# Four pieces of x written to DRAM behind earlier slots of the context projection

**Profiler page.** The page is one execution under the profiler, slowest core; times in us unless marked ns, Lnnn a source line. Parts: engine busy times, 40 slices in busy tenths (PEclk is TensorE's granted clock), DMA queues, the critical chain, the costliest instruction groups (busy, mean ns, idle before and its releaser), DMA issues.

```text
span 1635.6 us, 23380 instructions
## 1 busy us (share of the span) xinstructions
PE 1611.0 (98%) x8612; PEld 1385.9 (85%) x8612; DVE 1361.8 (83%) x1812; ACT 918.5 (56%) x1389; POOL 157.0 (10%) x221
## 2 busy tenths in 40 slices
PE   9999999999999999999999999999999999999996
PEld 8888888888888888888878888888887879999985
DVE  7998888989888879888986898887987978767676
ACT  6468564445576654656854566676443474445432
POOL 1100000001100000011111110010101101110000
PEclk9999999999999999999999999999999999999998
DMA  9975555668855655889977964445889968887662
GB/s 328 322 246 174 181 174 189 211 210 299 281 168 179 189 186 181 293 282 364 356 266 243 318 210 130 141 142 193 315 251 351 335 208 292 276 266 258 249 196 108
DMA packets 114316, 390.95 MB, mean 239 GB/s; under 512 B 18384, under 2 KB 19296, under 8 KB 112832
## 3 DMA queue, kind: packets, MB, share of 16 engines
q1 hardware_dynamic: 76100, 271.09, 47.8%
q0 software_dynamic: 27824, 101.18, 20.0%
q10 hardware_dynamic: 10286, 17.25, 3.1%
HBM read 383.19 MB, written 4.19 MB: 237 GB/s over the span
## 4 chain that ended last, share of the span: by engine, by line
PE 87%; DVE 5%; DMA 3%; ACT 3%; issue 2%; SPq 0%; ACTq 0%; DVEq 0%
PE L L400 20%; PE L L407 20%; PE L L401 20%; PE L L446 4%; PE L L442 4%; PE L L440 4%; DMA stage<-in_w_stream 2%; PE TP L548 2%; PE AB L2721 2%; DVE macc L751 1%; DVE wl L342 1%; PE TP L2445 1%; PE AB L2655 1%; PE AB L2737 1%; ACT wh L321 1%
## 5 line engine op out<-in xcount | busy, mean ns | idle before, releaser
L321 ACT ACTIVATE wh<-stage 128x1024 fp32r<-128x1024 f32 x504 | 530.1, 1057 | 429.1 <-DMA stage<-in_w_stream 165.8
L342 DVE TENSOR_TENSOR wl<-stage,wh 128x1024 fp32r<-128x1024 f32 x504 | 613.5, 1222 | 166.5 <-ACT wh L321 164.0
L400 PE MATMUL L<-wh,xth 128*128 128x512 f32 (+1 forms) x1692 | 673.0, 398 | 4.1 <-ACT wh L321 1.5
L401 PE MATMUL L<-wh,xtl 128*128 128x512 f32 (+1 forms) x1692 | 658.9, 389 | 0.0
L407 PE MATMUL L<-wl,xth 128*128 128x512 f32 (+1 forms) x1692 | 453.7, 389 | 1.1 <-DVE wl L342 1.1
L400 PEld LDWEIGHTS L<-wh,xth 128*128 128x128 f32 x1692 | 318.5, 188 | 67.3 <-ACT wh L321 2.4
L407 PEld LDWEIGHTS L<-wl,xth 128*128 128x128 f32 x1692 | 317.4, 188 | 67.4 <-DVE wl L342 1.9
L401 PEld LDWEIGHTS L<-wh,xtl 128*128 128x128 f32 x1692 | 318.5, 188 | 60.3
L751 DVE SCALAR_TENSOR_TENSOR macc<-mstage,scols,macc 128x1024 f32<-128x1024 f32 x240 | 307.2, 1281 | 10.4 <-DMA mstage<-in_w_mod 10.0
L829 POOL DMA_DIRECT2D mstage<-in_w_mod x192 | 138.9, 724 | 1209.4 <-DVE macc L751 1003.7
L440 PE MATMUL L<-xth,wh 128*128 128x256 f32 x512 | 125.8, 283 | 0.0
(11 more groups left out here) (301 smaller groups left out, 1525.0 us busy)
## 6 DMA issues: line engine op xcount, KB each, us to landing
stage<-in_w_stream SPq DMA_DIRECT2D x504, 512.0 KB, 4.7
mstage<-in_w_mod POOLq DMA_DIRECT2D x192, 512.0 KB, 6.4
arena<-in_ctx ACTq DMA_DIRECT2D x1, 2048.0 KB, 9.6
x_kept<-X ACTq DMA_DIRECT2D x4, 512.0 KB, 9.1
X<-x_kept ACTq DMA_DIRECT2D x1, 2048.0 KB, 11.0
arena<-in_b_ada ACTq DMA_DIRECT2D x2, 1024.0 KB, 10.1
arena<-in_ln_g ACTq DMA_DIRECT2D x2, 1024.0 KB, 9.1
X<-in_x SPq DMA_DIRECT2D x3, 512.0 KB, 8.5
```

The source lines that it names most:

```text
L321: nc.scalar.activation(wh[:, s % SPLITS].rearrange("p a b -> p (a b)"), stage[:, s % RING, :], ACT.Copy).then_inc(hi_ready, 1)
L342: nc.vector.tensor_tensor(wl[:, s % SPLITS].rearrange("p a b -> p (a b)"), stage[:, s % RING, :], wh[:, s % SPLITS].rearrange("p a b -> p ...
L400: nc.tensor.matmul(dst[:, t, 0:width], xh, w, start=start and k == 0, stop=False, skip_group_check=True)
L401: nc.tensor.matmul(dst[:, t, 0:width], xl, w, start=False, stop=False, skip_group_check=True)
```

**Starting point.**

| | us |
|---|---|
| three timed runs | 1637.98, 1640.15, 1640.41 |
| profiled execution, its own time | 1637.46 |
| its span in the trace | 1635.6 |
| TensorE busy | 1611.0 (98%) |
| VectorE busy | 1361.8 (83%) |
| ScalarE busy | 918.5 (56%) |
| GpSimd busy | 157.0 (10%) |

**Reference program.**

```
for l in range(DEPTH):
    h = rmsnorm(x, attn_norm_g[l]);  proj = h @ w_in[l]; ...
    x = x + jnp.concatenate([ya, yb], axis=-1) @ w_out[l]
return rmsnorm(x, final_norm_g)
```

**Patch.** The four writes are issued at other places of ScalarE's list, two slots apart: behind the split of slots 15, 17, 19 and 21. The first is preceded by a wait for X's last value. The wait of the gate weights at n = 20 for the same value stays. Nothing else is touched; `evac_kv(0)` waits for the same four landings.

```diff
-                if n in (24, 28, 32):
-                    keep_x((n - 24) // 4)
+                if n in (15, 17, 19, 21):
+                    if n == 15:
+                        act.wait_ge(once("x_final"), 2)
+                    keep_x((n - 15) // 2)
                 if n >= 28:
                     turn_modulated(n - 28, 1)
...
                     act.dma_start(pa[:, 0:256], A["tri"]).then_inc(once("tri"), 16)
-                    keep_x(3)
```

**Outcome.** The edit hardly moved the run time (+0.25%).

The changed kernel takes 1642.73 us (median of 12 runs, 1641.05 to 1644.51), the kernel before 1638.45 us beside it (12 runs, 1636.10 to 1640.88). The ratio is 1.0025 with a 95% interval of 1.0017 to 1.0033, so 4.1 us slower, between 2.8 and 5.4. The forecast was 4.0 us more, and the time lies in its range. The profiled execution of the changed kernel has a span of 1640.4 us, 4.8 us more than before. Lines behind the change stand one lower in its rows.

What follows compares the result with a forecast made beforehand. TensorE bounds the kernel, its wait here ending a line of loads on full DMA engines; 2.7 + 0.5 + 0.9 - 0.13 = 4.0 us, so 1640.15 + 4.0 = 1644.2 us (rounded up), 8 in 10 within 1639.6 to 1647.4.

Steps and rivals of the forecast that it cites:

- The sum: Traffic of the four writes less one saved issue makes the chain of loads and splits at 758 us 4.0 us later.
- Piece 0: First write, issued at 723.4 us, partly into idle DMA time: bounds 0 and 1.35 us, taken at 0.5.
- Pieces 1 and 2: Second and third writes, issued at 731.0 and 737.6 us, wholly in the full DMA stretch: 2.7 us together.
- piece 3: Fourth write, issued at 742.2 us behind the gate weights, served around 754 to 758: bounds 0 and 1.35, taken at 0.9.
- a piece's price: Where the DMA share is 1, each write puts weights and modulation units behind it off by up to 1.35 us.
- the wait and the issues: On ScalarE, the new wait has 2.3 us to spare and the four issues lie in idle time: no cost.
- The upper end of 2.7 us: Second and third writes counted in full, as VectorE's in-order list lets a late modulation unit hold up the split.
- The lower bound of 2.0 us: Each write's cost split half and half between the weights' and the modulation's queue: four writes delay the stream 2.0 us.
- The late gate weights: Rival, 12%: gate weights behind three writes on ScalarE's queue come late, 2 to 4 us on top, 1646 to 1648 us.
- The half microsecond before slots 23 to 25: TensorE's lead of about 3 us falls short of the later slots 23 and 24, a wait of about 0.5 us.
- The wait for xtl: TensorE's wait of 0.9 us before the transposes of 771 us becomes 4 to 4.5 us, near 775 us.
- The room before 731 us: DMA engines have 3.2 us idle in 720 to 731 us, but only 1.2 us in 725 to 730.

Runs made afterwards that it cites:

- e4: The changed kernel with each of the four early writes cut to 16 columns of 16 partitions, 2 KB; ratio to the kernel before 0.9993.
- e6: The kernel before with its first write of x moved from behind slot 24 to behind slot 21; ratio to the kernel before 1.0002.
- e8: The kernel before with its four writes two slots apart, behind slots 24, 26, 28 and 30; ratio to the kernel before 1.0000.
- e11: The kernel before run once more, unchanged, for a second profile; slot 26 at 25.9 us and the stretch 55.5 us.
- e10: The changed kernel with the gate weights issued behind slot 15, ahead of the first write of x; ratio to the kernel before 1.0001.
- e9: The changed kernel with 14 dummy products on TensorE before the transposes that wait; ratio to the kernel before 1.0031.
- e7: The kernel before with the gate weights issued behind slot 15 instead of slot 20, writes as before; ratio to the kernel before 0.9981.
- e1: The kernel before with one write moved early, behind slot 15, the others at their old places; ratio to the kernel before 1.0007.
- e2: The kernel before with two writes early, behind slots 15 and 17, the others behind slot 32 and in the next stage; ratio 1.0018.
- e3: The kernel before with three writes early, behind slots 15, 17 and 19, the fourth in the next stage; ratio 1.0013.
- e12: The kernel before with the gate weights issued behind slot 15, run a second time; ratio to the kernel before 0.9984.

**Why the prediction was right, and where it was not.**

**The bytes, the loads and the chain: right.** The sum had the chain 4.0 us later. Slot 26 was 4.7, and VectorE's second `xtl`, at the end of the chain, 4.5 (774.85 against 770.39). e4 shows that the loss goes with the bytes. The writes' packets fell about where the prediction had them: the second in 735 to 741 us, the third up to 747, the gate weights behind them up to some 753, the fourth from there to 761, before the load of slot 26 landed at 762.61. The loads of slots 19 to 22 took 7.7 to 10.4 us (before 7.1 to 8.3), those of slots 23 to 26 12.0 to 13.4 (before 10.4 to 11.2). One arrival was off: slot 23 was to be split 3.2 us later, near 754, and came 1.6 us later, at 752.62.

**The terms.** Piece 0 was taken at 0.5 and measured 0.1; its packets were through by 727 us, earlier than forecast and still in the stretch with room. Pieces 1 and 2 were taken at 2.7 and measured 3.7 together; piece 3 at 0.9 and 1.0. The middle term is 1.0 too small, a little more than one profile resolves, the others fit. The prediction held a piece's price to at most its own 1.35 us of all DMA engines; piece 1 measured 2.3 and the write behind slot 21 alone (e6) 2.0, though the mean of four stayed under it, at 1.2. That the writes at their old places cost nothing is shown by e4; e8's four, closer together there, cost 0.7 to 1.3. That the wait and the issues are free is shown by e4.

**Who gave way to the writes.** The upper end of 2.7 us was taken because VectorE had waited 3.08 us for a modulation unit, so that a late unit would hold up the stream as a late weight does. The runs don't bear that reason out. The weights' queue q1 and the modulation's q0 in 720 to 760 us (packets, MB, share), of the kernel before, then of the changed kernel:

```profile
q1 hardware_dynamic: 1900, 6.94, 48.0%
q0 software_dynamic: 1297, 4.72, 34.3%
```
```profile
q1 hardware_dynamic: 1669, 6.10, 41.9%
q0 software_dynamic: 1214, 4.44, 32.6%
```

ScalarE's queue moved 1.68 MB more (2.88 against 1.20). The stream gave up 0.84 MB and the modulation 0.28 (e11, the kernel before once more, has 6.85 and 4.72 MB). At the 6.94 MB in 40 us of before, 0.84 MB are 4.8 us of the stream, about the 4.7 that slot 26 lost. And in 731 to 757 us VectorE now waited for a modulation unit only once, for 0.92 us; its longer waits (1.99, 2.82) were for `wh`, that is for the stream's own loads. So the stream was hit for the most part directly, and the sum came near by another way than the one given for its largest term. Why the stream gave up three times as much as the modulation no run shows.

**The lower bound of 2.0 us.** The Trainium skill (DMA: Bandwidth & Descriptors, "Queues, rings and completion order") says that a DMA engine goes round the queues that have work, a packet at a time. From this the prediction had estimated a price of half of each write for the stream, 2.0 us. The measured 4.7 us and the 0.84 MB against 0.28 speak against that split; the turns themselves they neither show nor deny.

**The late gate weights.** The Trainium skill's ring order (same page and section) was the condition of this rival. The weights came through by some 753 us, and the first gate split at 758.17 did not wait. e10 takes the order away without taking the writes' price away.

**TensorE's waits: right in sum, off in place.** The half microsecond before slots 23 to 25 was 0.6 us before slot 24. The wait for xtl was expected before the transposes of 771 us, those of the second `xtl`, as 4 to 4.5 us near 775. It came one slot earlier, before those of the first, with 3.2 us. In the kernel before these had run at 766.88 without a wait, with `xtl` ready at 765.75 + 0.69: under half a microsecond of room that I had not looked at.

**Missing: the clock.** No step spoke of it. Behind the wait of 3.2 us TensorE ran its next slot near the lower level, 1.4 us net (e9). So in the profile the stretch grew by 5.9 = 4.5 (the chain) + 1.4 (the clock). Against the stretch of e11 the loss is 5.3. The interval of the times reaches from 2.8 to 5.4, so the two agree, but that the forecast's 4.0 is met by a time of 4.1 is luck in part: the profile has more than the sum did, by a term that the sum lacked. Behind the stretch nothing is won back that could be told from chance: from the reading back of X (1225.8, now 1231.4) to the last output it is 405.9 us where it was 406.7, and 407.7 in e11.

**The room before 731 us** was judged right for a write. For the gate weights e7's expectation gave it 1.2 us, and moving them there brought slot 26 forward by 2.7 us.

**What to carry to other kernels.**

Ask of a DMA that has no deadline of its own what the loads beside it still have to lose. The same 512 KB cost nothing that could be seen where TensorE's lead was growing or the line of work behind was bound by other engines, and 1 to 2.3 us where the lead was on its way down to 3 us and the DMA engines were full. The share is full in both, so read the lead (from the end of a slot's split to its first product) and VectorE's idle time too, and move first the transfer that wastes most of the DMA engines' time, here the gate weights, into the stretch in which they idle.

**What the runs showed of the hardware.**

- TensorE's wait and the granted clock of the 5 us window in or behind it: 1.2 us, 1.00 (e1); 1.9 us, 0.67 (e2); 2.2 us, 0.66 (e3); 3.2 us, 0.52 and then 0.80. A later wait, before the decay sums near 850 us, is 2.5 to 2.9 us long in all 14 profiles. Behind it the clock stayed at 1.00 in five of them (e2, e3, e6, e9, e12; the wait of e3 was 2.9 us) and fell to between 0.63 and 0.80 in the lowest 5 us window of the other nine. So the length of the wait alone does not settle it here. The clock behind this wait explains some of the scatter between executions of one kernel, which e7 and e12 are: from the first decay sum to the first low-rank product of the next projection e7 takes 75.5 us, e12 74.0. The windows of TensorE, of e7 and of e12:

```profile
845.00:850.00 5.00, 4.82 (x14) 0.66 1.02 343
```
```profile
845.00:850.00 5.00, 4.64 (x21) 1.00 0.93 315
```

- A low clock costs only what the engines behind leave open: 0.25 us in e2 and e3, 1.4 us in the changed kernel, of 1.6 and 2.8 us that the slot behind the wait took longer.
- A full DMA share is not a throughput. At 1.02 the 16 engines moved 254 GB/s with the gate weights' 8 KB rows, each for one partition, among the loads (743 to 751 us of the kernel before); at 1.01 they moved 391 just before (731 to 743 us), and at 1.03 417 in 731 to 757 us of e10.
